# First norm of a fused decoder layer: x in four DMA pieces, squares on two engines, the sum over pieces on TensorE

**Profile.** One profiled execution on the slowest core, in us unless ns is written; L12 is line 12 of the kernel. 1 busy time (PEld: TensorE's weight loads), 2 busy tenths in 40 slices (PEclk: granted clock), 3 DMA queues, 4 the chain that ended last, 5 costly groups with the idle time before them and its releaser, 6 DMA issues.

```text
span 1752.9 us, 26348 instructions
## 1 busy us (share of the span) xinstructions
PE 1571.8 (90%) x10933; PEld 1290.5 (74%) x10933; DVE 746.6 (43%) x1299; ACT 269.0 (15%) x521; POOL 100.1 (6%) x184
## 2 busy tenths in 40 slices
PE   4999899999999897889977899759988999999994
PEld 3887699987866686667654688646877888888883
DVE  4226774334555712434342100130227665456654
ACT  1014201110332102233332010100011000000001
POOL 0000000000000003000000222301000000000000
PEclk9999999999998988999898887759999999999997
DMA  4223210010230156612210456443321230312211
GB/s 154 73 82 87 75 32 28 29 50 28 85 105 24 60 195 152 122 61 85 70 52 19 139 192 197 128 122 109 140 96 49 97 144 9 135 49 97 84 61 49
DMA packets 67929, 156.14 MB, mean 89 GB/s; under 512 B 13425, under 2 KB 32946, under 8 KB 66498
## 3 DMA queue, kind: packets, MB, share of 16 engines
q1 hardware_dynamic: 42194, 97.01, 16.7%
q0 software_dynamic: 16400, 48.43, 9.0%
q10 hardware_dynamic: 9216, 9.02, 1.5%
HBM read 140.52 MB, written 18.04 MB: 90 GB/s over the span
## 4 chain that ended last, share of the span: by engine, by line
PE 83%; DVE 9%; ACT 4%; issue 2%; DMA 2%; POOL 0%; ACTq 0%; DVEq 0%; POOLq 0%
PE PS L2059 23%; PE PS L250 19%; PE PS L240 13%; PE PS L1681 4%; PE PS L1765 2%; PE PS L1709 2%; PE PS L1430 1%; PE PS L1405 1%; PE PS L1436 1%; PE PS L573 1%; PE PS L585 1%; PE PS L586 1%; ACT arena L1465 1%; DMA arena<-gate_rows 1%; PE PS L265 1%
## 5 line engine op out<-in xcount | busy, mean ns | idle before, releaser
L240 PE MATMUL PS<-xn,ring 128*128 128x260 f32 x1152 | 279.3, 397 | 18.5 <-DVE xn L332 5.8
L2059 PE MATMUL PS<-arena 128*128 128x260 f32 x1208 | 275.7, 382 | 0.0
L240 PEld LDWEIGHTS PS<-xn,ring 128*128 128x128 f32 x1152 | 222.5, 197 | 62.7 <-DVE xn L332 6.6
L2059 PEld LDWEIGHTS PS<-arena 128*128 128x128 f32 x1208 | 229.6, 190 | 35.4
L250 PE MATMUL PS<-xn,ring 128*128 128x260 f32 x928 | 206.0, 385 | 1.5 <-DVEq L259 1.5
L250 PEld LDWEIGHTS PS<-xn,ring 128*128 128x128 f32 x928 | 177.2, 191 | 29.0 <-DVEq L259 1.6
L250 PE MATMUL PS<-arena,ring 128*128 128x260 f32 x512 | 120.2, 397 | 2.2 <-DVE arena L1964 1.6
L250 PEld LDWEIGHTS PS<-arena,ring 128*128 128x128 f32 x512 | 100.9, 199 | 18.9 <-DVE arena L1964 2.0
L2059 PE MATMUL PS<-xn,arena 128*128 128x260 f32 x304 | 74.8, 390 | 8.1 <-DVE xn L2117 8.1
L1681 PE MATMUL PS<-arena 128*128 128x256 f32 x256 | 73.6, 457 | 2.4 <-DVE arena L1821 2.4
L2059 PEld LDWEIGHTS PS<-xn,arena 128*128 128x128 f32 x304 | 58.7, 194 | 18.4 <-issue 8.4
(11 more groups left out here) (466 smaller groups left out, 2140.3 us busy)
## 6 DMA issues: line engine op xcount, KB each, us to landing
ring<-in_w SPq DMA_DIRECT2D x73, 512.0 KB, 3.6
ring<-in_w_up SPq DMA_DIRECT2D x28, 512.0 KB, 4.3
arena<-in_pages SPq DMA_DIRECT2D x64, 192.0 KB, 3.8
arena<-in_pages POOLq DMA_DIRECT2D x64, 192.0 KB, 3.8
arena<-in_w_up SPq DMA_DIRECT2D x16, 512.0 KB, 4.3
gate_rows<-gst ACTq DMA_DIRECT2D x24, 260.0 KB, 3.9
arena<-gate_rows POOLq DMA_DIRECT2D x24, 260.0 KB, 3.3
ring<-in_w SPq DMA_DIRECT2D x24, 256.0 KB, 2.9
```

Source lines behind the costliest of these rows:

```text
L240: ins = nc.tensor.matmul(PS[:, 2 * bank + half, 0:HALF], weight(g, k), XN[:, k, half * HALF:(half + 1) * HALF], start=k == 0, stop=k == KT ...
L2059: ins = nc.tensor.matmul(product_ps(n, x), w[:, k * 128:(k + 1) * 128], src[:, k, :], start=k == 0, stop=k == kts - 1)
```

**Starting point.**

| what | value |
|---|---|
| median of 3 runs | 1763.02 us (1762.18 to 1764.18) |
| the profiled execution's own time | 1754.64 us |
| its span in the profile | 1752.9 us, 26,348 instructions |
| TensorE matmul busy | 1571.8 us (90% of the span) |
| VectorE busy | 746.6 us (43%) |
| ScalarE busy | 269.0 us (15%) |
| GpSimd busy | 100.1 us (6%) |
| chain that ended last, by engine | TensorE 83%, VectorE 9%, ScalarE 4%, issue 2%, DMA 2% |
| mean granted TensorE clock | 0.927 of full speed |

**Task.**

```python
def rmsnorm(x, g):
    xf = x.astype(jnp.float32)
    y = xf * lax.rsqrt(jnp.mean(xf * xf, axis=-1, keepdims=True) + RMS_EPS)
    return (y * g.astype(jnp.float32)).astype(x.dtype)

def trunk_layer(x, lp, nsa_fn, m_state, r_state):
    B, T, _ = x.shape
    h = rmsnorm(x, lp['norm1_g'])
    m_qk, m_v, m_o, m_if, a_q, a_kv, a_gate, r_cols, merge = split_last(h @ lp['w_in'], IN_SPLITS)
    ...
    x = x + merged.astype(x.dtype) @ lp['w_out']
    h2 = rmsnorm(x, lp['norm2_g'])
    gte, up = jnp.split(h2 @ lp['w_gate_up'], 2, axis=-1)
    x = x + (jax.nn.silu(gte) * up) @ lp['w_down']
    return x, nsa_new, m_new, r_new
```

**Change tried.** x comes on SyncE's queue as four transfers of two tiles each, ahead of the weights, and the weights no longer wait for x. GpSimd fetches `prm` first, then only the first 256 columns of `cn` (the identity and the ones), and the rest of `cn` when the last piece of x has landed; TensorE waits for that rest before its first use of it in the next phase. For each piece j, ScalarE squares tile 2j, VectorE squares tile 2j+1 and adds the two, and TensorE multiplies the pair with the ones, accumulating in PSUM over the four pieces. The mean, the root, the reciprocal and the scaling are as before.

```diff
--- before.py
+++ after.py
@@ -338,32 +338,40 @@
                 pe.wait_ge(*at(tag, "out", k))
                 part(pe, g, bank, range(k, k + 1))
 
+        X_PIECES = range(KT // 2)
+
         class Norm1:
             def pe(pe):
-                pe.wait_ge(*at("cn"))
-                norm_pe(pe, "norm1", SQ)
+                pe.wait_ge(*at("ones"))
+                for j in X_PIECES:
+                    pe.wait_ge(*at("norm1", "pair", j))
+                    for half in range(2):
+                        ins = nc.tensor.matmul(PS[:, 6 + half, 0:HALF], C("ones"), SQ[:, 2 * j + 1, half * HALF:(half + 1) * HALF],
+                                               start=j == 0, stop=j == KT // 2 - 1)
+                ins.then_inc(*step("pe", "norm1", "sum"))
                 first_product(pe, start["rwkv"], 0, "norm1")
 
             def act(act):
-                act.wait_ge(*at("x"))
-                squares_act(act, "norm1", X0, SQ, range(KT // 2, KT))
+                for j in X_PIECES:
+                    act.wait_ge(*at("x", j))
+                    nc.scalar.activation(SQ[:, 2 * j, :], X0[:, 2 * j, :], ACT.Square).then_inc(*step("act", "norm1", "square", j))
                 root_act(act, "norm1")
 
             def dve(v):
-                v.wait_ge(*at("x"))
+                for j in X_PIECES:
+                    v.wait_ge(*at("x", j))
+                    nc.vector.tensor_tensor(SQ[:, 2 * j + 1, :], X0[:, 2 * j + 1, :], X0[:, 2 * j + 1, :], ALU.mult).then_inc(*step("dve"))
+                    v.wait_ge(*so_far("dve"))
+                    v.wait_ge(*at("norm1", "square", j))
+                    nc.vector.tensor_tensor(SQ[:, 2 * j + 1, :], SQ[:, 2 * j + 1, :], SQ[:, 2 * j, :], ALU.add).then_inc(*step("dve", "norm1", "pair", j))
                 v.wait_ge(*at("prm"))
-                nc.vector.tensor_tensor(SQ[:, 0:4, :], X0[:, 0:4, :], X0[:, 0:4, :], ALU.mult).then_inc(*step("dve"))
-                v.wait_ge(*so_far("dve"))
-                v.wait_ge(*at("norm1", "square", KT - 1))
-                for n in (4, 2, 1):
-                    nc.vector.tensor_tensor(SQ[:, 0:n, :], SQ[:, 0:n, :], SQ[:, n:2 * n, :], ALU.add).then_inc(*step("dve", "norm1", "squares"))
-                    v.wait_ge(*so_far("dve"))
                 norm_dve(v, "norm1", X0, XN, "g1")
 
             def pool(p):
-                p.dma_start(region(0, KT * TOK), io["x"]).then_inc(*moved("x"))
-                p.dma_start(cn[:, :], io["cn"]).then_inc(*moved("cn"))
                 p.dma_start(prm[:, :], io["prm"]).then_inc(*moved("prm"))
+                p.dma_start(cn[:, 0:256], io["cn"][:, 0:256]).then_inc(*moved("ones"))
+                p.wait_ge(*at("x", KT // 2 - 1))
+                p.dma_start(cn[:, 256:NCN], io["cn"][:, 256:NCN]).then_inc(*moved("cn"))
 
 
         a = 0
@@ -464,6 +472,7 @@
                 for t in (11, 12, 13):
                     pe.wait_ge(*at("raw", t))
                 pe.wait_ge(*at("kk_squares"))
+                pe.wait_ge(*at("cn"))
                 bones(pe, TMPr, ("kk_sums",))
                 pe.wait_ge(*at("lora"))
                 soon_pe(pe, 1, 3, range(0, 4))
@@ -2245,7 +2254,9 @@
                 sp.dma_start(ring[:, g % RING * 1024:g % RING * 1024 + n], io["w"][g, :, 0:n]).then_inc(
                     *moved("weights", g, lane=g % RING))
 
-            sp.wait_ge(*at("x"))
+            for j in X_PIECES:
+                o = slice(2 * j * TOK, (2 * j + 2) * TOK)
+                sp.dma_start(region(0, KT * TOK)[:, o], io["x"][:, o]).then_inc(*moved("x", j, lane=j))
             for g in range(start["fill"]):
                 weights_in(g)
             sample_pages()
```

**Forecast.** The head's unoverlapped chain, from the wait for prm through VectorE's squares and adds to TensorE's sum, was the bound: its end moves from 22.5 to 13 us, saving 9.5 to 10 us, giving 1753 us, range 1748.5 to 1757.

**Effect.** The kernel now needs 0.67% less time.

| what | before | after |
|---|---|---|
| median of 5 runs | 1763.02 us (1761.69 to 1766.37) | 1751.01 us (1748.93 to 1754.45) |
| ratio after / before | | 0.9933, 95% interval 0.9917 to 0.9950 |
| the profiled execution: its time, its span, its mean granted clock | 1754.64 us, 1752.9 us, 0.927 | 1750.9 us, 1749.2 us, 0.924 |
| end of TensorE's sum, in the trace | 22.55 us | 13.16 us |
| end of the first product, in the trace | 37.67 us | 28.98 us |

What follows compares the result with a forecast made beforehand.

Steps and rivals of the forecast that it cites:

- without a break: Behind the first product: TensorE runs with no break, so what the change takes off the head moves the whole program forward.
- Landing of x: Head: piece 0 lands near 4.7 us, each further piece 1.6 us later, piece 3 at 9 to 9.7, last pair near 11.
- The sum on TensorE: Head: sixteen instructions instead of four, 6.2 to 14.5 us at 0.52 us each; pace rises, so done near 13 us.
- From the sum to the first product: Head, behind TensorE's sum: the steps up to the first product, 5.8 us, stay as they were.
- its slow start: First product: its slow start, 9.31 us for 32 instructions against 0.22 us each afterwards, stays, as TensorE idles before it.
- the larger gain: First product: if it then runs at its later pace, the gain is up to 13 us instead of 9.5 to 10.
- The weights were there in time: Head, before the first product: the weights land before they are needed.
- The strongest way to no gain: Behind the head: TensorE's granted clock, 0.927, falls earlier by as much, time stays 1763 us; chance of the same time 0.06.

**Why the prediction was right, and where a step of it missed.**

**The main cause.** The time fell by 11.8 us (8.8 to 14.6) mainly because the head of the kernel, up to the end of the first product, got 8.7 us shorter: 28.98 us instead of 37.67. I call this the lead of the head. The prediction had the lead move the whole program forward, since TensorE runs without a break behind the first product. Without a break is too strong, as TensorE is busy for 91% of what follows (1563.5 of 1720.2 us in the kernel after), but the lead did move forward: with the 128x128 of ones written by GpSimd instead of fetched, the first product ended 9.72 us earlier than in the kernel before, and a product that starts at 494.51 us there started 9.69 us earlier. With x held back until four weight tiles had landed, and all else as in the change, the lead fell to 2.1 us and the gain to 3.2 us (-0.4 to 6.7). Over all seven changed kernels that were timed, the gains were on average 1.1 us over the leads.

**Which part brought what.** Step by step from the kernel before, by the end of the first product:

- Fetching the parameters ahead of x, one line moved, brought 2.87 us (37.67 to 34.80). VectorE had waited until 13.6 us for a transfer that it needs only for the gain factors.
- The rest of the new transfers (x on SyncE's queue in four pieces, the ones early) brought 1.07 us more, to 33.73.
- Working by pieces brought another 4.75 us, to 28.98. The squares and adds overlap with the landing of x, and the last pair is ready 1.5 us after the last piece, where the squares and adds in a row took 6.7 us from the landing of x.

Neither half makes the gain alone. The transfers with the old arithmetic led by 3.9 us, and the pieces with the old transfers by 3.7 us, since there TensorE still waited for the constants until 12.8 us. The wait for the parameters is met twice in the change: they are fetched first, and VectorE waits for them only behind the squares. The run with the pieces and the old transfers has the second as well, so part of its 3.7 us is that wait; no run has the later wait alone.

**Landing of x.** Predicted: piece 0 near 4.7 us, the last at 9 to 9.7, the last pair near 11. Measured: 4.61, 9.05 and 10.55. Taking 3.7 us for the first piece and 1.6 us for each further one, from the transfers of before, was sound: they took 3.72 us and on average 1.48.

**The sum on TensorE: the step that missed.** Predicted: from 6.2 us, at 0.52 us for each of sixteen instructions and faster towards the end, done near 13. Measured: from 7.96 us, 5.20 us long (0.33 each), done at 13.16. The end was right because two errors cancelled. The prediction did not price the landing of the ones: 128 KB that landed at 7.92 us, 5.82 us after issue, while x was landing too and the DMA engines moved 365 GB/s from 2 to 7.92 us. And TensorE was faster than assumed. With the ones written by GpSimd instead, the sum started at 6.36 us and ended at 11.93, so the late ones cost 1.23 us at the end of the sum and 1.03 at the end of the first product. The Trainium skill, in "DMA: Bandwidth & Descriptors", section "Anatomy of one DMA — SWDGE (gpsimd) path", fits such a transfer as 2.0 us plus its bytes at 436 GB/s. That would be 2.3 us for 128 KB, an estimate from the page, and the ones would have been there before the first piece was squared and added, at 6.06 us; here, beside the transfers of x, the trace shows 5.82 us, and the measurement decides. The 53 KB of parameters, first on the same queue, landed after 4.8 us beside those transfers and after 2.3 us where x was issued behind them.

**From the sum to the first product, and its slow start.** Predicted: 5.8 us stays, and the first product starts slowly again. Measured: 5.82 us against 5.81, and 9.99 us for the product against 9.31. TensorE idled from 13.16 to 18.98 us, its granted clock fell to 0.50 (1.2 of 2.4 GHz), and 13 instructions took 5.52 us at that level against 22 in 4.50 us at full clock. The longer sum made no difference that shows: the first product took 8.91 to 10.20 us in the four kernels with a sum of sixteen instructions and 9.31 to 9.95 us in the four with a sum of four. So the larger gain that a product at its later pace would have brought did not come; the prediction put it at up to 13 us, but its own figures (32 instructions at 0.22 us instead of 9.31 us, 2.3 us less) give 11.8 to 12.3. The weights were there in time, as predicted: VectorE's `xn` released the first product, and no transfer did.

**The sum of the prediction.** It forecast 9.5 to 10 us and 1753 us; the head led by 8.7 us, and the time was 1751.01, inside the range of 1748.5 to 1757. At the end of the sum the lead was 9.39 us, and the first product, 0.7 us longer than before, took off the rest. So the head gave about 1 us less than forecast and the time fell by about 2 us more: that the total came so near is in part luck.

**The gain was not given back later, but a part of the size stays open.** The strongest way to no gain was that TensorE's granted clock would fall earlier by as much. In the two profiled executions something like it stands: the spans differ by only 3.7 us, as behind the first product the one of before took 1715.2 us and the one of after 1720.2. Of these 5 us, 2.9 were lost before 250 us; at 188 to 215 us the granted clock was 0.85 and then 0.76, against 0.93 and 0.94 in the same work of the kernel before. But this is a scatter of single executions. The kernel before ran in 1753 to 1769 us over 50 later runs, and the stretch behind the first product took about 1723 us with a lead of 2.1 as with one of 9.7. The granted clock of the timed runs speaks against a fall, too: its mean was 0.923 in the five runs of the kernel after and 0.925 in the 50 of the kernel before, and the head makes up about that difference. By the column the clock was 0.88 over the 28.98 us of the head after and 1.00 over the 37.67 us before, which is 0.002 of the mean over the span (an estimate, with the head of one trace for all runs).

Of the 11.8 us, 8.7 are shown to be the head. The other 3 us may be scatter of the clock or something small behind the head; the timed runs, good to about 3 us, do not tell. Part of them may be the runs of the kernel before: its five beside the kernel after had a median of 1763.02 us, the 50 later ones 1760.40 and 1761.39 in two sets. Against these 1751.01 us would be a gain of 9.4 to 10.4 us, but they were not run beside it.

**What to carry to other kernels.**

At the start of a kernel, list what each engine's first wait needs, and fetch that first: one small transfer at the end of a queue held VectorE from 10.1 to 13.6 us, and moving it up made x land only half a microsecond later. When a large input is cut into pieces so that work overlaps with its landing, the next wait is often a small operand of the consumer (here 128 KB of ones, 1 us of the head): price it as a transfer that shares the engines, or make it on chip. Where a single profile pair shows a smaller difference than the timed runs, compare the stretch that was changed and the rest apart; in five of the six later experiments the first product ended within half a microsecond of what was expected beforehand (in the sixth 1.4 us late, of which 0.96 came from a table load that moved), while the rest varied by up to 11 us between executions of the eight kernels.

**What the hardware showed that was not expected.**

- A 128 KB transfer took 5.82 us to land while 2 MB of x and the weights went to the same DMA engines; a 512 KB weight tile later took 3.6 us. A transfer of 53 KB took 4.8 us behind x and 2.3 us ahead of it.
- With four waits ahead of ScalarE's first square instead of one, its table load (1.28 us) moved from 0.89 us to behind the waits, at 9.14 us, and the first product ended 0.96 us later than with one wait.
- In the kernel before, the clock column read 1.00 over the first 3.64 us of the first product, though its instructions took 0.40 us each against 0.22 afterwards. In the kernel after the column read 0.50 over the same product's first instructions, which took 0.42 us each, so the durations are the surer sign there.
